# Moving the expert blocks, the cache loads and two fills in a one-layer encoder step

### Which function is being tuned?

```python
proj = x @ w_in                                    # 1024 -> q,k,v, indexer, z, xBC, dt, gates
attn = dsa_attend(...)                             # indexer scores -> top-k keys -> softmax -> values
y_ssm = ssm_branch(xbc_raw, z, dt_raw, ...)        # causal conv, chunked scan (SSD), gate, norm
out = (sig(g_a) * (attn @ w_attn_br) + sig(g_m) * (y_ssm @ w_ssm_br)) @ w_out
h = layer_norm(alpha * x + out)
# PEER: 8 heads, each picks 16 of 16384 experts per token
s1, s2 = q_half1 @ keys1.T, q_half2 @ keys2.T      # top 16 of 128 each, then top 16 of 256 sums
ug, vg = u[expert], v[expert]                      # 128 rows of 4 KB per token from each table
y = layer_norm(alpha * h + einsum(gate * gelu(h . ug), vg))
```

### Which lines change?

The table of places changes. Blocks (second and third pass): none at the four `z` and the four `gates` places (before: one each); one at every `item3` place (before: one at every other one); one after the other two and one at `select`, `seg`, `y` and `late` (before: one); two at `xbt` and at each of the eight `last` places (before: one). A new place `dt` holds no block. Fills (first pass): two at the new place `dt`, ahead of the tails, one at `keys`, and one at `item1` and at every other `item2` (before: one at every `item1` and `item2`). In the loading queue of the first pass the caches, the gate bias and the expert keys move from behind the fifth conv weight to behind the qkv weights, the rest of the constants from behind the fifth to behind the sixth conv weight, and the six old states from ahead of the first z weight to behind the second. By counting places, 62 blocks stood in the second and 61 in the third pass before, and 63 ran alone at the end; now 64 stand in each of the two passes, 16 beside the last search and 50 alone.

```diff
--- before.py
+++ after.py
@@ -54,8 +54,8 @@
 LATE = 8
 STATES, SOON = 8, 6
 FILLS = 8
-FILL_AT = dict(item1=(1,), item2=(1,))
-SKIP_AT = dict(item3=(1, 0))
+FILL_AT = dict(dt=(2,), keys=(1,), item1=(1,), item2=(1, 0))
+TICKS_AT = dict(dt=(0,), z=(0,), gates=(0,), select=(2, 1), xbt=(2,), seg=(2, 1), y=(2, 1), late=(2, 1), last=(2,))
 LN2_AT = {2 * BLOCKS + 12: 0, 2 * BLOCKS + 24: 1}
 TILE = (2, 0, 1)
 
@@ -123,7 +123,7 @@
 
 
 def tick_places(place):
-    return SKIP_AT.get(place, (1,))
+    return TICKS_AT.get(place, (1,))
 
 
 def fill_places(place):
@@ -444,24 +444,24 @@
                         sp.dma_start(rowsin[24:28, :], a["conv_w"][0]).then_inc(rows_in, 16)
                         sp.dma_start(rowsin[28:29, :], a["conv_b"]).then_inc(rows_in, 16)
                         sp.dma_start(normin[0:16, :], a["ssm_norm_w"][0].rearrange("(c p) -> c p", p=P)).then_inc(rows_in, 16)
-                    if q.first and i == 4:
+                    if q.first and i == 5:
                         sp.dma_start(cst[:, P:], a["table"][:, P:]).then_inc(const_in, 16)
-                        for v in range(KVH):
-                            sp.dma_start(q.kc[:, v, :].rearrange("p (b n) -> p b n", b=DEC_B),
-                                         a["cache_k"][0][:, :, v, :].rearrange("b s n -> s b n")).then_inc(cache_in, 16)
-                        sp.dma_start(q.kc[:, 4, :].rearrange("p (b n) -> p b n", b=DEC_B),
-                                     a["cache_kidx"][0].rearrange("b s n -> s b n")).then_inc(cache_in, 16)
-                        sp.dma_start(q.vc, a["cache_v"][0].rearrange("b s v n -> s b (v n)")).then_inc(cache_in, 16)
-                        sp.dma_start(bgrow[0:4, :], a["b_gate"][0].rearrange("(r n) -> r n", n=512)).then_inc(bg_in, 16)
-                        sp.dma_start(q.keys2[:, 0, :], a["peer_keys1"][0]).then_inc(keys_in, 16)
-                        sp.dma_start(q.keys2[:, 1, :], a["peer_keys2"][0]).then_inc(keys_in, 16)
                 for j in range(4):
                     load(wtile(w_in, 512 * j), 512, (sb_filled, at["qkv"][1] + j + 1))
                 if q.first:
-                    for c in range(SOON):
-                        old_state(c)
+                    for v in range(KVH):
+                        sp.dma_start(q.kc[:, v, :].rearrange("p (b n) -> p b n", b=DEC_B),
+                                     a["cache_k"][0][:, :, v, :].rearrange("b s n -> s b n")).then_inc(cache_in, 16)
+                    sp.dma_start(q.kc[:, 4, :].rearrange("p (b n) -> p b n", b=DEC_B),
+                                 a["cache_kidx"][0].rearrange("b s n -> s b n")).then_inc(cache_in, 16)
+                    sp.dma_start(q.vc, a["cache_v"][0].rearrange("b s v n -> s b (v n)")).then_inc(cache_in, 16)
+                    sp.dma_start(bgrow[0:4, :], a["b_gate"][0].rearrange("(r n) -> r n", n=512)).then_inc(bg_in, 16)
+                    sp.dma_start(q.keys2[:, 0, :], a["peer_keys1"][0]).then_inc(keys_in, 16)
+                    sp.dma_start(q.keys2[:, 1, :], a["peer_keys2"][0]).then_inc(keys_in, 16)
                 for j in range(8):
                     if q.first and j == 2:
+                        for c in range(SOON):
+                            old_state(c)
                         store_new_rows(q)
                     load(wtile(w_in, O_Z + 512 * j if j < 4 else O_GATE + 512 * (j - 4)), 512,
                          (fill_done, j + 1) if q.first else (sb_filled, at["z"][1] + j + 1))
@@ -714,6 +714,7 @@
                     for j in range(8):
                         sf.give(in_tile(sbank(), j))
                         step("z" if j < 4 else "gates")
+                step("dt")
 
 
                 phase("tails")
```

### What does the profiler show before the change?

The page is one execution under the profiler, slowest core; times in us unless marked ns, Lnnn a source line. Parts: engine busy times, 40 slices in busy tenths (PEclk is TensorE's granted clock), DMA queues, the critical chain, the costliest instruction groups (busy, mean ns, idle before and its releaser), DMA issues.

```text
span 2034.0 us, 20547 instructions
## 1 busy us (share of the span) xinstructions
PE 1516.4 (75%) x7481; PEld 714.7 (35%) x7481; DVE 1071.7 (53%) x2722; ACT 441.4 (22%) x1119; POOL 859.8 (42%) x776
## 2 busy tenths in 40 slices
PE   6779898886879566787978886778798655655654
PEld 6534465356433222433465332234333111111111
DVE  2332177155582552924666643747626995454443
ACT  1021323011111442321221104333402221111111
POOL 0000000003434574635443334755535667677763
PEclk9889878998989878889988988778699666666676
DMA  7766365649999898889999998878899989999996
GB/s 234 246 193 234 136 187 153 239 164 344 364 365 369 302 329 320 287 311 399 355 378 353 364 344 304 306 290 305 293 347 401 318 298 370 382 370 368 367 376 228
DMA packets 256708, 625.15 MB, mean 307 GB/s; under 512 B 20548, under 2 KB 82180, under 8 KB 256424
## 3 DMA queue, kind: packets, MB, share of 16 engines
q0 software_dynamic: 110736, 402.88, 53.2%
q1 hardware_dynamic: 145872, 220.95, 31.1%
HBM read 611.55 MB, written 12.23 MB: 307 GB/s over the span
## 4 chain that ended last, share of the span: by engine, by line
PE 40%; DMA 18%; DVE 15%; POOL 13%; issue 7%; ACT 4%; another core or an unknown queue 1%; SPq 1%; DVEq 0%; ACTq 0%; POOLq 0%
POOL BIG L532 13%; DMA wbuf<-in_w_in_dram 11%; PE bank L681 11%; PE bank L613 7%; PE bank L569 6%; PE bank L666 4%; DVE BIG L1333 4%; DMA BIG<-in_peer_v_dram,BIG 4%; PE bank L930 4%; PE bank L644 3%; ACT BIG L1015 3%; DMA wbuf<-in_peer_wq_dram 2%; DVE BIG L1599 1%; DVE BIG L1571 1%
## 5 line engine op out<-in xcount | busy, mean ns | idle before, releaser
L532 POOL DMA_INDIRECT BIG<-in_peer_u_dram,BIG x384 | 446.3, 1162 | 831.1 <-DVEq L1726 459.7
L569 PE MATMUL bank<-BIG 64*64 64x512 f32 x3072 | 513.3, 785 | 256.8 <-DMA BIG<-in_peer_v_dram,BIG 151.3
L532 POOL DMA_INDIRECT BIG<-in_peer_v_dram,BIG x384 | 410.5, 1069 | 319.4 <-PE bank L569 202.1
L1333 DVE CUSTOM_DVE_ANT_0 BIG<-BIG 128x1024 f32<-128x1024 f32 x384 | 459.8, 1223 | 157.8 <-DMA BIG<-in_peer_u_dram,BIG 150.0
L569 PEld LDWEIGHTS bank<-BIG 64*64 64x64 f32 x3072 | 117.3, 159 | 599.6 <-issue 422.6
L1015 ACT ACTIVATE BIG<-bank 128x512 f32<-128x512 f32 (+5 forms) x267 | 126.4, 490 | 774.6 <-PE bank L666 191.8
L681 PE MATMUL bank<-wbuf,BIG 128*128 128x512 f32 x576 | 272.3, 630 | 24.1 <-DMA wbuf<-in_w_in_dram 16.0
L666 PE MATMUL bank<-BIG,wbuf 128*128 128x128 f32 x1152 | 149.2, 295 | 62.5 <-DMA wbuf<-in_w_in_dram 57.5
L613 PE MATMUL bank<-wbuf,BIG 128*128 128x512 f32 x384 | 181.2, 627 | 12.9 <-DMA wbuf<-in_w_in_dram 12.9
L1015 ACT ACTIVATE BIG<-cst,small 128x64 f32<-128x64 f32 x384 | 111.8, 339 | 344.6 <-DVE small L1328 279.1
L681 PEld LDWEIGHTS bank<-wbuf,BIG 128*128 128x128 f32 x576 | 113.4, 202 | 178.3 <-issue 144.0
(11 more groups left out here) (163 smaller groups left out, 1092.1 us busy)
## 6 DMA issues: line engine op xcount, KB each, us to landing
wbuf<-in_w_in_dram SPq DMA_DIRECT2D x36, 2048.0 KB
wbuf<-in_w_in_dram SPq DMA_DIRECT2D x24, 1536.0 KB
wbuf<-in_w_ssm_br_dram SPq DMA_DIRECT2D x12, 2048.0 KB
wbuf<-in_peer_wq_dram SPq DMA_DIRECT2D x12, 2048.0 KB
wbuf<-in_w_attn_br_dram SPq DMA_DIRECT2D x6, 2048.0 KB
wbuf<-in_w_out_dram SPq DMA_DIRECT2D x6, 2048.0 KB
BIG<-in_state_ssm_dram SPq DMA_DIRECT2D x16, 512.0 KB, 6.6
out_s_ssm_dram<-BIG SPq DMA_DIRECT2D x16, 512.0 KB, 3.9
```

Of the source, the lines that this page charges most:

```text
L532: pool.indirect_dma_start(slot, None, table, bass.IndirectOffsetOnAxis(ap=eidx[:, col:col + 1], axis=0)).then_inc(done, 16)
L569: last = mm(acc[i][64 * half:64 * half + 64, :], dg[rows, :], vslot[k][rows, 512 * half:512 * half + 512], start=False, stop=False, skip_g ...
L1333: nc.vector.tensor_tensor_reduce(uslot[s], uslot[s], H[k // BLOCKS], 1.0, 0.0, ALU.mult, ALU.add, dots[k % 2][:, j:j + 1]).then_inc(dot_do ...
```

### How fast was the old version?

| | before |
|---|---|
| time, median of 3 (us) | 2024.82 (2023.17 to 2035.11) |
| profiled execution: time, span (us) | 2035.85, 2034.0 |
| TensorE busy | 1516.4 us, 75% |
| VectorE busy | 1071.7 us, 53% |
| GpSimd busy | 859.8 us, 42% |
| ScalarE busy | 441.4 us, 22% |
| read from HBM | 611.55 MB |
| mean rate over the span | 307 GB/s |
| granted TensorE clock, mean | 0.832 |

### What was predicted before the run?

From 470 us on, transfers were taken to bound most of the kernel. Passes and tail at -34 us, cache loads at -14 and fills at -8 gave -56, taken as -50: 1975 us, range 1945 to 2012.

### What happened to the run time?

The edit cost 1.1% of the run time.

The changed kernel is slower: 2053.89 us against 2031.39 us, medians of ten runs each, ratio 1.0108 with a 95% interval of 1.0077 to 1.0138. The profiled execution has a span of 2058.3 us, the one of before 2034.0 us, so the two traces differ by 24.3 us.

The account below looks back on a forecast made before the run.

Parts of the forecast that it names:

- the sum of stage lengths: Whole kernel: passes and tail +6 +34 -74 = -34 us, with -14 and -8 in the first pass, sum -56 us.
- Emptying z and gates saves 27 us in each pass: z and gates, two passes: without eight blocks, 44 us of transfer and about 67 us of TensorE work remain, saving 27 us each.
- The scan grows from 80 to 95 us: Scan, second and third pass: five more blocks at 370 GB/s lengthen it from 80 to 95 us.
- Three or four blocks more in the attention cost 4 us: Attention, each of two passes: bytes with three or four more blocks would still nearly fit its 133 us, so +4.
- Two blocks more at the end of a pass cost 11 us: End of each of two passes: two blocks moved there add 11 us.
- Each pass grows by 3 us and does two or three blocks more: Second and third pass: each gains 3 us and does two or three blocks more, +6 us together.
- The last search +34, then 13 blocks fewer, -74: End: last search takes 16 blocks instead of 8, 123 us at 370 GB/s, +34; then 50 blocks remain instead of 63, -74.
- The first pass saves 14 us at the cache loads and 8 us at the fills: First pass: cache loads hide behind the qkv weights, -14 us; two fills move to where TensorE waits, -8 for both.
- The way it was to end slower: Searches and scan wait for each added pair: 35 us more per pass, last search 160 us, about 2060; slower by over 1%: 0.09.

### Why was the prediction wrong?

The prediction was 1975 us, range 1945 to 2012 us, faster by over 1% with a chance of 0.78. The kernel took 2053.89 us and is slower by 1.08% (0.77 to 1.38).

**The main cause.** Behind the first pass the kernel is mostly bound by its transfers, 625 MB in the whole kernel before and after. The z and gates stage was the one in which they were best packed (377 and 367 GB/s), and the change took its blocks out. Without them the stage is shorter, but its products still keep TensorE busy for 63 and 64 us, while its weights are only 45 us of transfer: the rate falls to 266 and 257 GB/s, and GpSimd, with its ring full, stands still for 74 us. With z and gates emptied and nothing else changed behind the first pass the kernel took 1.024 of the time before (2036.82 us with these blocks in place, 2088.84 without). With five blocks more in the scan it took 0.999 while z and gates were full and 1.010 when they were empty (2036.03 and 2058.83 us); the whole change took 1.011. So emptying the stage costs 1.1 to 2.4%, and the fuller scan gives back 1.4% of it; the blocks added in the attention and at the end of a pass change nothing that could be measured. In the changed kernel itself putting the blocks back into z and gates brought nothing (1.0117), because the blocks of a tile then run out before the next search is done.

In idle time of the transfers (length beyond the bytes at 372 GB/s) the whole change loses 41 us in z and gates, wins 41 us in the scan, and loses 14.5 us in the attention and 6 us in the last search and the rest. Against a second trace with the blocks at their old places (the first pass alone changed) it loses 46, wins 26, and loses 4 and 4 us.

**The step that failed** is the sum of stage lengths. By it each pass was to grow by 3 us, the end to shrink by 40 and the first pass by 22. The passes grew by 20.7 and 20.9 us, the end shrank by 16.4 and the first pass by 0.9. The three misses, 36, 24 and 21 us, are the whole distance from -56 to +24 us. The terms one by one:

**Emptying z and gates saves 27 us in each pass.** The sign was right, the size 17.8 and 20.4 us (86.8 to 69.0 us, 90.0 to 69.6 us). (Its own figures, 95 less 67 us, give 28.) What failed is to count this as a saving: the blocks taken out carry 16.8 MB, 45 us at 372 GB/s, and these have to be moved elsewhere. A stage of 87 us at 377 GB/s that becomes one of 69 us at 266 GB/s has lost time. The forecast had the two figures that say so side by side, 44 us of transfer and 67 us of TensorE work, and put no price on the gap between them.

**The scan grows from 80 to 95 us.** Right: ya and scan grew by 15.1 and 13.1 us with five blocks more, and their rate rose from 291 and 273 to 367 and 343 GB/s. There was slack, and pairs of blocks used it, though how much is uncertain: with the blocks at their old places the scan of the second pass moved 291 GB/s in one trace and 343 in another.

**Three or four blocks more in the attention cost 4 us.** Wrong; it grew by 9.1 and 21.4 us. Its rate of about 305 GB/s was taken as room, but added blocks did not fill that room: in the changed kernel with the blocks of z and gates back the attention took 131.0 and 151.3 us against 121.4 and 128.7 us with the scan's blocks alone, at the same idle time (16.9 and 26.4 against 16.0 and 26.3 us). A block there cost its whole transfer.

**Two blocks more at the end of a pass cost 11 us.** The stretch from the end of the scan to the end of the pass grew by 16.6 us in the second pass (125.1 to 141.7) and by 8.9 us in the third (107.1 to 116.0).

**Each pass grows by 3 us and does two or three blocks more.** From the first conv product of a pass to that of the next the second pass went from 562.2 to 582.9 us; from there to the last `wq` product the third went from 565.4 to 586.3 us. Some 21 us each: the four terms above come to 23 us in either pass, and conv with qkv took 2 us less.

**The last search +34, then 13 blocks fewer, -74.** From the last `wq` product to the end the time fell from 454.9 to 438.5 us, by 16.4 instead of 40 us. Here the forecast read the table of places as if blocks could be drawn forward at will. The blocks of the last tile need the indices of the last search; their first gather went out at 1629.2 us before and at 1660.1 us now, and from there both kernels needed about the same (404.8 and 398.2 us) for the same 64 blocks. Only five blocks more in the passes could shorten the end at all, by some 28 us at the forecast's 5.7 us a block, and a later last search pushes the whole end back. The same bound shows in the run with the changed kernel's table and z and gates full again (1.0117): the 64 blocks were used up early, GpSimd waited 102.9 us for indices, and the hole stood at the end of each pass instead of in its middle.

**The first pass saves 14 us at the cache loads and 8 us at the fills.** The first gain came: the first qkv product starts at 69.0 instead of 84.7 us. It was gone before the second pass, whose first product starts at 450.6 instead of 451.5 us. The third fill waits for a weight behind the stores, fills and attention together give back eleven of the sixteen us (`ya` starts at 232.3 instead of 236.7 us), and the scan of the first pass the rest (`ym` at 354.4 and 354.5 us). The first pass changed alone measured 1.0005 (0.9963 to 1.0047).

The three terms put together: -0.9 us to the start of the second pass, +20.7 and +20.9 us in the passes, -16.4 us behind them, make the 24.3 us between the two spans.

**The way it was to end slower**, pairs in scan and searches waiting on VectorE, named about 2060 us (added to the 2024.82 us of before, its own terms, twice 35 and 71 less 74 and 22 us, give about 2070). That is near the measured time by luck, since the cause is another: with the scan's pairs and nothing else changed behind the first pass the kernel took 0.9990 (0.9955 to 1.0024) of the time before.

**What stays open.** Why the attention idles more behind an emptied stage (50 to 61 us in both passes together where z and gates were empty, 35 to 46 us where they were full) is seen in the traces and was not isolated. Nor is it known why the scan of the second pass idled 22.5 us in one trace and 7.7 us in another with the blocks at the same places. Whether the cost of an emptied stage goes by idle transfers or in part by the number of blocks pushed to the end was not settled either: with only the z places emptied the kernel took 1.0077 of the time before (1.0041 to 1.0114), and half of 2.4% would be 1.012. A placement that fills the scan and leaves no hole elsewhere was not tried.

### What carries over to other kernels?

Where transfers bound a span of several stages, do not add up what each stage gains in length; add up, stage by stage, the time in which the transfers idle, and ask of a move what idle time it closes and what it opens. Work that is taken from a stage at full rate has to be moved through another one, and a shorter stage at a lower rate is a loss. Work that hangs on a search can't be drawn ahead of it: using it up early leaves the same hole later.

### What did the runs show of the hardware that was not expected?

With the first pass changed alone, z and gates of the third pass moved 392 GB/s over 87 us, and before the change a stretch of 50 us at the end of the third pass 401 GB/s, while the long run at the end, which is nearly all gathers, held 345 to 347 GB/s over 400 us in the two kernels. The stretch before the change:

```profile
1525.00:1575.00 50.00, 41.12 (x183) 17.66 (x176) 30.28 (x90) 10.99 (x28) 24.73 (x23) 0.93 1.03 401
```

Here weights and gathers together moved more than the gathers nearly by themselves; why was not tested.

The Trainium skill, HBM Reference, Specifications (TRN2), gives about 358 GB/s as a core's share and says that a core streaming alone measures well above it. The stages with weights agree with the second (367 to 401 GB/s before the change and with the first pass alone changed); the gathers at the end stayed below the first.
